# Chunk mask carried by extra contraction rows of the score matmuls; high and low parts stacked in differential scores and latent values

### Which function is being tuned?

```python
SEQ, CHUNK = 512, 64
A_HEADS, A_QK_DIM, A_V_DIM = 4, 64, 128
B_HEADS, B_NOPE_DIM, B_ROPE_DIM, B_V_DIM = 8, 64, 32, 64
...
def chunk_causal_mask(lo, hi):
    q_chunk = jnp.arange(lo, hi) // CHUNK
    k_chunk = jnp.arange(hi) // CHUNK
    return k_chunk[None, :] <= q_chunk[:, None]
...
def differential_attention(q1, q2, k1, k2, v, lam, scale):
    def block(lo, hi):
        mask = chunk_causal_mask(lo, hi)
        s1 = jnp.einsum('bqhd,bkhd->bhqk', q1[:, lo:hi], k1[:, :hi]).astype(jnp.float32) * scale
        s2 = jnp.einsum('bqhd,bkhd->bhqk', q2[:, lo:hi], k2[:, :hi]).astype(jnp.float32) * scale
        p = masked_softmax(s1, mask) - lam * masked_softmax(s2, mask)
        return jnp.einsum('bhqk,bkhd->bqhd', p.astype(v.dtype), v[:, :hi])
...
def latent_attention(q_nope, q_rope, k_nope, k_rope, v, scale):
    def block(lo, hi):
        mask = chunk_causal_mask(lo, hi)
        s = (jnp.einsum('bqhd,bkhd->bhqk', q_nope[:, lo:hi], k_nope[:, :hi])
             + jnp.einsum('bqhr,bkr->bhqk', q_rope[:, lo:hi], k_rope[:, :hi])).astype(jnp.float32) * scale
        p = masked_softmax(s, mask)
        return jnp.einsum('bhqk,bkhd->bqhd', p.astype(v.dtype), v[:, :hi])
```

### Which lines change?

- The mask matmul goes from the scores of both A and B. Rows 96 to 127 of the contraction now hold the mask: a row for each of the 8 chunks, with a one-hot of the query's chunk on one side and the large negative number for later chunks on the other. In B they stand behind the 96 rows of the head; in A they stand in the second of the two matmuls.
- The scores of A are two matmuls of 128 rows in place of three: [q high; q low] with [k high; k high], and [q high; 0; mask] with [k low; 0; mask]. ScalarE evicts the keys in two halves of 64 rows, and makes two copies for each head (`a_dup_act`: q high to a second tile, k high to the lower rows).
- The values of B are two matmuls in place of three: [v high, v low] side by side as weights with p high, and v high with p low. The upper and lower 64 rows that come out are added by ScalarE and VectorE (`b_lower_act`, `b_add_dve`), and the split of the sum then reads SBUF (`b_mhi_act`, `b_mlo_dve`).
- In A the four blocks of scores are made without a pause, the fourth in the banks of the transposes (`TRQ`, `TRK`); the transposes of the next head therefore wait for the exponentials of the fourth block. The sums for A's output norm move to banks 0 and 1, and one subtraction (`mlo` of A) goes from VectorE to GpSimd.

```diff
     vb0 = cursor[0]
-    (vbhi, vblo), _ = pair("vb", [P, NB, B_HEADS * B_V])
+    vb, _ = place("vb", [P, NB, B_HEADS, 2 * B_V], F32R)
     pt0 = cursor[0]
     (pthi, ptlo), _ = pair("pt", [P, TWS])
     pn, _ = place("pn", [P, TWS], F32)
     bq0 = cursor[0]
-    (bqhi, bqlo), _ = pair("bq", [P, SEQ])
-    (bkhi, bklo), _ = pair("bk", [P, SEQ])
+    aq2, _ = place("aq2", [P, 2, SEQ], F32R)
+    ak2, _ = place("ak2", [P, 2, SEQ], F32R)
+    bqhi, bqlo, bkhi, bklo = aq2[:, 0, :], aq2[:, 1, :], ak2[:, 0, :], ak2[:, 1, :]
...
-    (akhi, aklo), end = pair("ak", [P, SEQ], at=bq0)
-    (aqhi, aqlo), end = pair("aq", [P, 2, SEQ], at=end)
-    assert end <= bq0 + 4 * (4 * SEQ + 4 * NB * A_DIM + 4 * NB * B_ROPE)
+    aq1, end = place("aq1", [P, 2, SEQ], F32R, at=bq0 + 4 * 4 * SEQ)
+    ak1, end = place("ak1", [P, 2, SEQ], F32R, at=end)
+    assert end <= cursor[0]
+    M0 = B_QK
...
             pe.wait_ge(S("kr_lo"), 1)
+            pe.wait_ge(S("cmask"), 4)
         else:
             pe.wait_ge(S("h_plo"), 3 * u)
         for b in range(NB):
             o, w = b_score_of(b), SW[b]
             for n, (a, c) in enumerate(((bqhi, bkhi), (bqhi, bklo), (bqlo, bkhi))):
-                nc.tensor.matmul(o, a[0:B_QK, b * P:(b + 1) * P], c[0:B_QK, 0:w], start=(n == 0), stop=False,
-                                 skip_group_check=True)
-            last = nc.tensor.matmul(o[:, w - 256:w], ident_r[:], cmask[:, 0 if b == 0 else 1, :], start=False,
-                                    stop=True, skip_group_check=True)
+                last = nc.tensor.matmul(o, a[:, b * P:(b + 1) * P], c[:, 0:w], start=(n == 0), stop=(n == 2),
+                                        skip_group_check=True)
...
     def b_values_pe(pe, u, kb):
         pe.wait_ge(S("h_plo"), 3 * u + min(kb + 1, 3))
         if kb == 0:
-            wait(pe, "h_mlo", u)
-        c = slice(P * (u // 2), P * (u // 2) + P)
-        for n, (a, t) in enumerate(((vbhi, pthi), (vbhi, ptlo), (vblo, pthi))):
-            last = nc.tensor.matmul(bank[OUT][:, TQ[kb]:SEQ], a[:, kb, c], t[:, V_AT[kb]:V_AT[kb] + TW[kb]],
-                                    start=(kb == 0 and n == 0), stop=(kb == NB - 1 and n == 2))
+            wait(pe, "b_add", u)
+        for n, (rows, t) in enumerate(((P, pthi), (B_V, ptlo))):
+            last = nc.tensor.matmul(bank[OUT][0:rows, TQ[kb]:SEQ], vb[:, kb, u, 0:rows],
+                                    t[:, V_AT[kb]:V_AT[kb] + TW[kb]], start=(kb == 0 and n == 0),
+                                    stop=(kb == NB - 1), skip_group_check=True)
         if kb == NB - 1:
             last.then_inc(S("h_o"), 1)
-    def b_out_act(act, u):
+    def b_rows(u):
+        return slice(64 * (u % 2), 64 * (u % 2) + 64)
+
+    def b_lower_act(act, u):
         act.wait_ge(S("h_o"), u + 1)
-        r = slice(64 * (u % 2), 64 * (u % 2) + 64)
-        nc.scalar.activation(mhi[r, A_HEADS + u // 2, :], bank[OUT][r, :], ACT.Copy).then_inc(S("h_mhi"), 1)
-
-    def b_out_dve(dve, u):
+        wait(act, "h_mlo", u - 1)
+        nc.scalar.activation(bo[b_rows(u), :], bank[OUT][B_V:P, :], ACT.Copy).then_inc(S("b_lower"), 1)
+
+    def b_add_dve(dve, u):
+        dve.wait_ge(S("b_lower"), u + 1)
+        r = b_rows(u)
+        nc.vector.tensor_tensor(bo[r, :], bank[OUT][0:B_V, :], bo[r, :], ALU.add).then_inc(S("b_add"), 1)
+
+    def b_mhi_act(act, u):
+        act.wait_ge(S("b_add"), u + 1)
+        r = b_rows(u)
+        nc.scalar.activation(mhi[r, A_HEADS + u // 2, :], bo[r, :], ACT.Copy).then_inc(S("h_mhi"), 1)
+
+    def b_mlo_dve(dve, u):
         dve.wait_ge(S("h_mhi"), u + 1)
-        r = slice(64 * (u % 2), 64 * (u % 2) + 64)
-        nc.vector.tensor_tensor(mlo[r, A_HEADS + u // 2, :], bank[OUT][r, :], mhi[r, A_HEADS + u // 2, :],
+        r = b_rows(u)
+        nc.vector.tensor_tensor(mlo[r, A_HEADS + u // 2, :], bo[r, :], mhi[r, A_HEADS + u // 2, :],
...
     def a_score_of(b, j):
         if b < 2:
             return bank[b][:, 256 * j:256 * j + 256]
-        return bank[(2, 6)[j]][:, 0:384] if b == 2 else bank[j][:]
+        return bank[(2, 6)[j]][:, 0:384] if b == 2 else bank[(TRQ, TRK)[j]][:]
     def a_scores_pe(pe, u, b):
         if b == 0:
             pe.wait_ge(*at_a("qlo", 2 * u + 2))
-            pe.wait_ge(*at_a("klo", u + 1))
+            pe.wait_ge(*at_a("klo", 2 * u + 2))
+            pe.wait_ge(S("a_dup"), 2 * u + 2)
             if u == 0:
+                pe.wait_ge(S("a_rows"), 4)
...
         for j in range(2):
-            if b == 3:
-                pe.wait_ge(*at_a("e", 8 * u + 2 * j + 2))
             o = a_score_of(b, j)
-            for n, (a, c) in enumerate(((aqhi, akhi), (aqhi, aklo), (aqlo, akhi))):
-                nc.tensor.matmul(o, a[:, j, b * P:(b + 1) * P], c[:, 0:w], start=(n == 0), stop=False,
-                                 skip_group_check=True)
-            last = nc.tensor.matmul(o[:, w - 256:w], ident_r[:], cmask[:, 0 if b == 0 else 1, :], start=False,
-                                    stop=True, skip_group_check=True)
+            for n, (a, c) in enumerate(((aq1, ak1), (aq2, ak2))):
+                last = nc.tensor.matmul(o, a[:, j, b * P:(b + 1) * P], c[:, j, 0:w], start=(n == 0), stop=(n == 1),
+                                        skip_group_check=True)
...
     def a_qk_pe(pe, u):
-        pe.wait_ge(S("pj_add"), u // 2 + 1)
+        pe.wait_ge(S("pj_add"), 4)
         if u == 0:
             pe.wait_ge(S("h_qlo"), B_HEADS)
             pe.wait_ge(S("h_klo"), B_HEADS)
         else:
-            pe.wait_ge(*at_a("qlo", 2 * u))
-            pe.wait_ge(*at_a("klo", u))
-            wait(pe, "a_on", u - 1)
+            pe.wait_ge(*at_a("e", 8 * u - 1))
         for i in range(NB):
             last = nc.tensor.transpose(bank[TRQ][:, i * P:(i + 1) * P], qa[:, u // 2, i, P * (u % 2):P * (u % 2) + P], M["ident"])
         last.then_inc(S("h_qt"), 1)
         pe.wait_ge(S("pj_k"), u // 2 + 1)
+        if u:
+            pe.wait_ge(*at_a("e", 8 * u))
...
             r = slice(64 * j, 64 * j + 64)
-            nc.scalar.activation(aqhi[r, j, :], bank[TRQ][r, :], ACT.Copy).then_inc(S("h_qhi"), 1)
+            nc.scalar.activation(aq1[0:A_DIM, j, :], bank[TRQ][r, :], ACT.Copy).then_inc(S("h_qhi"), 1)
         act.wait_ge(*at_a("kt", u + 1))
-        nc.scalar.activation(akhi[:], bank[TRK][:], ACT.Copy).then_inc(S("h_khi"), 1)
+        for j in range(2):
+            r = slice(64 * j, 64 * j + 64)
+            nc.scalar.activation(ak1[0:A_DIM, j, :], bank[TRK][r, :], ACT.Copy).then_inc(S("h_khi"), 1)
+
+    def a_dup_act(act, u):
+        act.wait_ge(*at_a("qhi", 2 * u + 2))
+        nc.scalar.activation(aq2[0:A_DIM, :, :], aq1[0:A_DIM, :, :], ACT.Copy).then_inc(S("a_dup"), 1)
+        act.wait_ge(*at_a("khi", 2 * u + 2))
+        nc.scalar.activation(ak1[A_DIM:P, :, :], ak1[0:A_DIM, :, :], ACT.Copy).then_inc(S("a_dup"), 1)
     def a_qk_dve(dve, u):
         for j in range(2):
             dve.wait_ge(*at_a("qhi", 2 * u + j + 1))
             r = slice(64 * j, 64 * j + 64)
-            nc.vector.tensor_tensor(aqlo[r, j, :], bank[TRQ][r, :], aqhi[r, j, :], ALU.subtract).then_inc(S("h_qlo"), 1)
-        dve.wait_ge(*at_a("khi", u + 1))
-        nc.vector.tensor_tensor(aklo[:], bank[TRK][:], akhi[:], ALU.subtract).then_inc(S("h_klo"), 1)
-
-    def a_zero_dve(dve):
+            nc.vector.tensor_tensor(aq1[A_DIM:P, j, :], bank[TRQ][r, :], aq1[0:A_DIM, j, :],
+                                    ALU.subtract).then_inc(S("h_qlo"), 1)
+        for j in range(2):
+            dve.wait_ge(*at_a("khi", 2 * u + j + 1))
+            r = slice(64 * j, 64 * j + 64)
+            nc.vector.tensor_tensor(ak2[0:A_DIM, j, :], bank[TRK][r, :], ak1[0:A_DIM, j, :],
+                                    ALU.subtract).then_inc(S("h_klo"), 1)
+
+    def a_rows_dve(dve):
         dve.wait_ge(S("h_s"), 3 * B_HEADS)
-        for t in (aqhi, aqlo):
-            nc.vector.memset(t[64:128, 0, :].bitcast(F32), 0.0)
-            nc.vector.memset(t[0:64, 1, :].bitcast(F32), 0.0)
+        for t in (aq2, ak2):
+            nc.vector.memset(t[A_DIM:M0, :, :].bitcast(F32), 0.0).then_inc(S("a_rows"), 1)
+            nc.vector.tensor_copy(t[M0:P, 1, :], t[M0:P, 0, :]).then_inc(S("a_rows"), 1)
+
+    O_SUM, O_SPREAD = 0, 1
...
         if u < A_HEADS - 1:
-            pe.wait_ge(*at_a("klo", u + 2))
-        rs_sum_pe([(osq, P)], M["ones"][:, 0:1], 1, TRK)
+            pe.wait_ge(*at_a("e", 8 * u + 10))
+        rs_sum_pe([(osq, P)], M["ones"][:, 0:1], 1, O_SUM)
...
-            pe.wait_ge(*at_a("qlo", 2 * u + 4))
-        rs_spread_pe(pe, f"o{u}", TRQ)
+            pe.wait_ge(*at_a("e", 8 * u + 12))
+        rs_spread_pe(pe, f"o{u}", O_SPREAD)
...
+
+    def a_mlo_pool(pool, u):
+        pool.wait_ge(*at_a("mhi", u + 1))
+        nc.gpsimd.tensor_tensor(mlo[:, u, :], on[:], mhi[:, u, :], ALU.subtract).then_inc(S("h_mlo"), 1)
...
             for u in range(A_HEADS):
+                if u:
+                    a_mlo_pool(pool, u - 1)
...
```

(66 more changed lines are left out.)

### Where does the old version spend its time?

One profiled execution on the slowest core, in us unless ns is written; L12 is line 12 of the kernel. 1 busy time (PEld: TensorE's weight loads), 2 busy tenths in 40 slices (PEclk: granted clock), 3 DMA queues, 4 the chain that ended last, 5 costly groups with the idle time before them and its releaser, 6 DMA issues.

```text
span 1287.9 us, 16944 instructions
## 1 busy us (share of the span) xinstructions
PE 1258.3 (98%) x6308; PEld 1071.2 (83%) x6308; DVE 570.0 (44%) x995; ACT 584.7 (45%) x959; POOL 528.9 (41%) x267
## 2 busy tenths in 40 slices
PE   8899989999999999999999999998999999999999
PEld 7799978888888888888878888887888888888887
DVE  7756677653221112221278888886322210122210
ACT  5657865554322122233367777885433321222310
POOL 4465520265445344445432222221744444344442
PEclk9999999999999999999999999999999999999999
DMA  5221110033233222332211111110322242222331
GB/s 203 84 69 46 38 50 17 17 111 115 98 114 101 80 82 98 98 129 84 82 54 56 54 49 65 56 59 16 115 88 95 101 135 72 86 96 96 113 125 41
DMA packets 29143, 105.84 MB, mean 82 GB/s; under 512 B 3360, under 2 KB 3616, under 8 KB 29088
## 3 DMA queue, kind: packets, MB, share of 16 engines
q1 hardware_dynamic: 28944, 105.07, 24.5%
q10 hardware_dynamic: 144, 0.02, 0.0%
HBM read 102.98 MB, written 2.10 MB: 82 GB/s over the span
## 4 chain that ended last, share of the span: by engine, by line
PE 89%; DVE 7%; ACT 2%; issue 1%; POOL 1%; DMA 0%; ACTq 0%; POOLq 0%; DVEq 0%
PE bank L342 23%; PE bank L343 22%; PE bank L346 22%; PE bank L1490 4%; PE bank L1521 2%; PE bank L1117 1%; PE bank L1451 1%; PE bank L958 1%; PE bank L960 1%; PE bank L962 1%; PE bank L1066 1%; PE bank L1356 1%; PE bank L1046 1%; PE bank L1357 1%; PE bank L1358 1%
## 5 line engine op out<-in xcount | busy, mean ns | idle before, releaser
L331 POOL TENSOR_TENSOR w_lo<-wraw,w_hi 128x1024 fp32r<-128x1024 f32 (+4 forms) x180 | 456.4, 2537 | 696.7 <-ACT w_hi L319 696.7
L342 PE MATMUL bank<-h_hi,w_hi 128*128 128x512 f32 x896 | 350.8, 391 | 0.0
L343 PE MATMUL bank<-h_lo,w_hi 128*128 128x512 f32 x896 | 349.0, 389 | 0.0
L319 ACT ACTIVATE w_hi<-wraw 128x1024 fp32r<-128x1024 f32 (+4 forms) x180 | 197.9, 1101 | 236.5 <-DVE x L664 125.6
L346 PE MATMUL bank<-h_hi,w_lo 128*128 128x512 f32 x896 | 221.8, 389 | 0.0
L342 PEld LDWEIGHTS bank<-h_hi,w_hi 128*128 128x128 f32 x896 | 168.3, 188 | 35.7 <-issue 1.1
L346 PEld LDWEIGHTS bank<-h_hi,w_lo 128*128 128x128 f32 x896 | 168.2, 188 | 34.9
L343 PEld LDWEIGHTS bank<-h_lo,w_hi 128*128 128x128 f32 x896 | 168.3, 188 | 34.2
L342 PE MATMUL bank<-f_hi,w_hi 128*128 128x512 f32 x352 | 136.9, 389 | 0.0
L343 PE MATMUL bank<-f_lo,w_hi 128*128 128x512 f32 x352 | 136.9, 389 | 0.0
L627 ACT ACTIVATE f_hi<-fa 128x512 f32 (+1 forms) x44 | 27.9, 633 | 217.1 <-DVE fa L653 217.1
(11 more groups left out here) (277 smaller groups left out, 2007.0 us busy)
## 6 DMA issues: line engine op xcount, KB each, us to landing
wraw<-in_w_in SPq DMA_DIRECT2D x120, 512.0 KB, 3.2
wraw<-in_w_down SPq DMA_DIRECT2D x32, 704.0 KB, 4.1
wraw<-in_w_ab SPq DMA_DIRECT2D x20, 512.0 KB, 3.3
x<-in_xt SPq DMA_DIRECT2D x8, 256.0 KB, 5.9
out<-x SPq DMA_DIRECT2D x8, 256.0 KB, 2.0
wraw<-in_w_ab SPq DMA_DIRECT2D x4, 416.0 KB, 5.9
wraw<-in_w_ab SPq DMA_DIRECT2D x2, 384.0 KB, 3.0
wraw<-in_w_ab SPq DMA_DIRECT2D x2, 256.0 KB, 2.8
```

The lines of the kernel that those rows point to most:

```text
L319: nc.scalar.activation(whi[:, s, 0:width], wraw[:, s, 0:width], ACT.Copy).then_inc(S("w_hi"), 1)
L331: nc.gpsimd.tensor_tensor(wlo[:, s, 0:width], wraw[:, s, 0:width], whi[:, s, 0:width], ALU.subtract).then_inc(S("w_lo"), 1)
L342: nc.tensor.matmul(out_bank, w, src_hi[kt], start=(kt == 0), stop=False)
L343: nc.tensor.matmul(out_bank, w, src_lo[kt], start=False, stop=False)
```

### How fast was the old version?

| | before |
|---|---|
| median of 3 runs | 1286.64 us |
| range | 1285.88 to 1288.28 us |
| the profiled execution's own time | 1289.69 us |
| its span | 1287.9 us |
| TensorE (PE) busy | 1258.3 us, 98% of the span |
| VectorE (DVE) busy | 570.0 us, 44% |
| ScalarE (ACT) busy | 584.7 us, 45% |
| GpSimd (POOL) busy | 528.9 us, 41% |
| share of PE in the chain of work that ended last | 89% |

### Faster or slower?

About level: a run takes 0.38% more time than it did.

The changed kernel took 1292.59 us (1292.19 to 1293.29) against 1287.68 us before: a ratio of 1.0038, with an interval of 1.0025 to 1.0051. It is slower by 4.9 us, where 12.5 us less were forecast.

A forecast was written before the change was run, and what follows sets the result against it. TensorE was taken to bound the kernel except in A's first head; of 18.3 us of removed matmuls, 7.9 (B) + 0 (A's first head) + 4.8 (A's later heads), about 12.5 us, would remain: 1274 us, range 1268 to 1281.

The forecast's parts named there:

- A's first head: A's first head: its first scores wait some 2.5 us, which its own 2.3 us of removed matmuls only repay; gain 0.
- ScalarE's copies: A heads: two copies of 1024 columns, about 1.05 us each, between the exponentials and the next scores.
- A's later heads keep 1.6 us each: A's three later heads: each keeps about 1.6 of 2.3 us, as transposes wait for the fourth block's exponentials; 4.8 in sum.
- The prices read from the trace: TensorE, A and B: a 256-wide matmul takes 0.12 us, a 384-wide 0.18, a 512-wide an estimated 0.24.
- the added copy and sum: B heads: the added row copies and adds go to engines with room; seven heads should keep 1.1 us each.
- removed matmuls count in full in B: B heads: a removed matmul is worth its start-to-start distance; 9.1 us removed, seven heads keep 1.1 us each, 7.9 in sum.
- The setup of A: Last B head: it loses its gain to longer setup ahead of A; seven others keep 1.1 us each.
- The strongest rival in the forecast: Every A head waits 2.5 us for copies and loses 2.9 to a lower clock: 21.6 us, 1290 us; slower 0.03.

### Why was the prediction wrong?

**What it said.** TensorE is busy almost without a gap in both kinds of heads, so each removed matmul is worth its start-to-start distance: 18.3 us in all, of which B's first seven heads keep 7.9 us, the last B head and A's first head nothing, and A's three later heads 1.6 us each. ScalarE's copies were to be the brake in A. The sum was 12.5 us less; measured were 4.9 us more (1287.7 to 1292.6). Of the profiled executions, 3.4 us apart, A's three later heads missed their forecast by 8.5 us, B's first seven by 5.2 and the last B head by 1.8.

**The main cause.** The step that failed most is "A's later heads keep 1.6 us each": they became 1.0, 1.1 and 1.7 us longer, because the forecast looked for a new wait on ScalarE alone and put the moved sums, and VectorE's work, at nothing. The change puts the sums for A's output norm behind all four blocks of scores in TensorE's order, and into a bank that the exponentials of the first block must leave first. VectorE reads these sums between its second and third maximum, in program order, and waited 1.65 us for them in each of three heads. In the kernel before the sums were ready by then, and it waited 1.2 us in this place for the third block of scores; the shorter scores should have cut that wait, and the sums put a longer one in its place. With the sums put back ahead of the third block, and in another bank, the wait fell to 0.29 us, A's second to fourth heads became 1.3, 1.3 and 1.6 us shorter (0.3 of the last is a shorter stretch at a lower clock), and the kernel took 1287.8 us against 1292.3 us for a kernel of the same set whose A heads are as long as the changed kernel's. That takes back as much as the slowdown, and the kernel is then 2.1 us faster than the kernel before in that set (1289.9). Whether the order or the bank held the sums up was not tried apart: by the trace the order alone keeps them until 200.11 us in the second head, and the exponentials 0.20 us longer.

**A full TensorE did not set the pace of every B head.** The prices read from the trace held where they could be seen (0.12 us for a matmul of 256 columns, about 0.23 for 512). But the forecast let each of B's first seven heads keep 1.1 us because TensorE was busy without a gap in all of them, and the same busy share went with three outcomes. Heads 2 and 7 kept it in full (12.04 to 10.92 and 10.93 us). Heads 1, 4 and 6 kept 0.55 to 0.6 us, and heads 3 and 5 grew by 0.6, from 12.36 to 12.95 and 12.98. TensorE fills the gaps of the softmax with projections in B, and with an output projection in A, so it can look full at the softmax's pace too. A kernel with the mask matmuls gone but B's values as before shows it: heads 3 and 5 still took 12.36 us, while their neighbours fell from 12.04 to 11.57. It also shows what stacking the values did to heads 3 and 5: the added copy and sum, which the forecast saw on engines with room, cost them 0.6 us each. Over all of B's heads the 5.2 us of matmuls that stacking saves were worth 0.6 us. So the step "removed matmuls count in full in B" failed as well: 2.7 us came of the 7.9 us.

**The copies on ScalarE were the wrong brake in A's later heads.** They take 2.1 us a head, as forecast, but end before the values matmuls that stand ahead of the next scores. A kernel without them in three heads had the same heads (18.54 and 18.55 us) and took 1292.3 us. Ahead of A's first scores they may count: in the last B head the copies end at 174.68 us, and TensorE, idle for 0.66 us, starts these scores at 174.88; the profile names nothing that it waited for, and no run tried it.

**VectorE was given more to do where it ends last.** Behind the probabilities of an A head it now subtracts the keys in two halves, 1.41 us in place of 0.69, since the halves come from different rows. The subtraction moved off it to GpSimd saves it 0.69 us and costs it 1.1: a four-column instruction that GpSimd's 1.5 us subtraction overlaps takes 1.24 us in place of 0.15. In the second head VectorE is busy for 15.08 us, against 13.87 before. With the sums alone put back a head is 17.2 us against 17.6 before, though 2.3 us of matmuls are gone from it. With the sums back and both of these taken away too, two heads took 16.25 and 16.33 us, 1.3 and 1.2 us under the kernel before, not far from the forecast 1.6; that kernel leaves out the second half of the key's low part.

**The heads at the seam of B and A.** The setup of A was forecast to eat the last B head's gain, 1.1 us; the head grew from 13.47 to 15.25 us. With the change in B alone it takes 12.68 us, so 2.6 us come from what the change adds to A's setup. VectorE's timeline in the changed kernel shows the zeros and mask rows ahead of the reciprocals, with ScalarE's probabilities waiting for them:

```profile
163.16 0.91 DVE L1336 MEMSET aq<- 32x1024 f32 x1 [0.27 <-issue]
164.11 0.42 DVE L1337 CAST aq<-aq 32x512 fp32r<-32x512 f32 x1
164.80 0.91 DVE L1336 MEMSET ak<- 32x1024 f32 x1 [0.27 <-issue]
165.74 0.42 DVE L1337 CAST ak<-ak 32x512 fp32r<-32x512 f32 x1
166.19 0.29 DVE L1091 RECIPROCAL tiny<-tiny 128x2 f32<-128x2 f32 x3
...
166.40 2.03 ACT L1097 ACTIVATE pn<-pn,tiny 128x256 f32<-128x256 f32 x4 [2.69 <-DVE tiny L1091]
```

The four took 3.0 us of VectorE against 2.4 us for the memsets before them, they end 6.5 us behind the head's start against 6.0, and the second key half and the copies come on top. How much is due to each was not measured apart. A's first head came out as forecast (22.48 against 22.38 us), but not for the forecast reason: TensorE waits in it, 5.2 us against 0.7 before, for the low parts of A's values, which VectorE makes (`va_lo`), and not for the copies.

**The clock counted in one head.** The strongest rival in the forecast had heads that wait for the copies and, idle, fall to a lower clock. In the third head the granted clock did fall (0.91, 1.00 before), but that head is as long (18.57 us) as the second one (18.55 us), which ran at 1.00. In the fourth it cost time. There TensorE, which has no next head to prepare, waits 3.42 us for the probabilities (1.37 before), and then runs about half of the output projection's twelve matmuls at the lower of its two levels, 1.2 GHz (granted clock 0.50), 0.43 us apart in place of 0.23. These are the windows of the twelve, up to the values, before and after:

```profile
245.62:248.42 2.80, 2.80 (x12) 2.33 (x13) 1.57 (x3) 0.68 (x2) 1.55 (x1) 1.00 0.00 0
...
247.48:251.69 4.21, 4.21 (x12) 3.38 (x13) 1.38 (x3) 0.21 (x1) 1.56 (x1) 0.65 0.00 0
```

They took 4.21 us at a mean clock of 0.65 in place of 2.80, 1.4 us more in a head that grew by 1.7. With the sums put back it was still 3.88 us. So the rival's mechanism was at work in this head, behind VectorE's wait and not behind the copies.

**What the change was worth.** Its part for B, alone, makes the kernel faster: 1285.2 us, 0.42% under the kernel before it (0.26% to 0.59%). Its part for A costs more than that gives; with the sums put back the whole change is 0.14% under the kernel before (0.04% to 0.23%), still behind the part for B alone.

### What carries over to other kernels?

A TensorE that is 100% busy because it has filler work need not be the one that ends a stage last: of seven heads in which it was full, two gave all of the removed matmuls' time and two got longer. Read the pace from the other engines' waits, since the one that waits for nothing is the one whose added instructions will cost. When a matmul group is moved to another bank or place, price who reads its result, in what program order, and not only the matmuls: here a sum of 1 us on TensorE cost some 4 us in three heads because an engine with little slack read it in the middle of its chain.

### What did the runs show of the hardware?

A subtraction on GpSimd was not free for VectorE. An instruction of VectorE with two small inputs in SBUF (128x4) took 0.15 us alone, 1.24 us beside GpSimd's subtraction and 2.32 us beside a weight split, and in both cases ended about when GpSimd did. The lines are VectorE's and GpSimd's in the changed kernel, in A's first and second heads:

```profile
188.07 0.75 DVE L1252 SCALAR_TENSOR_TENSOR pn<-e,tiny,pn 128x512 f32<-128x512 f32 x1
188.74 2.32 DVE L1256 SCALAR_TENSOR_TENSOR tiny<-tiny 128x4 f32<-128x4 f32 x1
...
208.38 1.24 DVE L1256 SCALAR_TENSOR_TENSOR tiny<-tiny 128x4 f32<-128x4 f32 x1
...
188.17 2.87 POOL L333 TENSOR_TENSOR w_lo<-wraw,w_hi 128x1024 fp32r<-128x1024 f32 x1 [8.90 <-ACT w_hi L321]
208.09 1.51 POOL L1377 TENSOR_TENSOR mixed_lo<-on,mixed_hi 128x512 fp32r<-128x512 f32 x1 [17.05 <-ACT mixed_hi L1373]
209.57 2.38 POOL L333 TENSOR_TENSOR w_lo<-wraw,w_hi 128x1024 fp32r<-128x1024 f32 x1
```

With the subtraction back on VectorE the same instruction took 0.16 us in the second head. Not every overlap cost VectorE time: the 512-column probabilities just ahead of it, also with two inputs in SBUF, had started 0.4 us before GpSimd's subtraction (207.71 us) and took 0.75 us, as before the change. Where they started 0.1 us before the weight split, in the first head, it was GpSimd's split that took longer (2.87 us against 2.38 in the second). Instructions of VectorE with one input in PSUM ran at their usual length beside GpSimd's next operation (0.68 us for the addition at 209.54). The Trainium skill, GPSIMD Engine Reference, section Specifications, says that GpSimd's interfaces to SBUF are shared with VectorE, with contention for VectorE instructions that have two SBUF inputs; the trace agrees, with 1.24 us against 0.15.
